# Sorted token rows of a mixture of experts: scatter of whole rows, or scatter of token numbers and indirect loads

**Profile.** How to read it: one execution, slowest core, us unless ns; L and a number is a source line. 1 busy time by engine, 2 the same in 40 slices (tenths; PEclk the granted TensorE clock), 3 DMA queues, 4 the chain that set the end, 5 groups by cost and what they waited for, 6 DMA issues and landing times. The chain is left out here.

```text
span 1993.0 us, 27558 instructions
## 1 busy us (share of the span) xinstructions
PE 1730.3 (87%) x11086; PEld 952.6 (48%) x11086; DVE 592.9 (30%) x1503; ACT 317.9 (16%) x708; POOL 176.2 (9%) x275
## 2 busy tenths in 40 slices
PE   6998776887899999999889986769878999999996
PEld 3555555665443443344345555556554344344343
DVE  2124666544211110110121536584531110111012
ACT  2121233113100000000021123331131000000001
POOL 0003023110100000000000112032010000000000
PEclk8999888897999999999989997989979999999998
DMA  8653000014999999999946330000449999999996
GB/s 348 253 211 101 17 2 1 17 43 170 372 427 428 428 428 427 428 428 427 389 174 234 148 117 1 1 2 18 180 162 389 427 427 428 428 427 427 428 427 261
DMA packets 50345, 520.81 MB, mean 261 GB/s; under 512 B 5841, under 2 KB 8017, under 8 KB 16209
## 3 DMA queue, kind: packets, MB, share of 16 engines
q1 hardware_dynamic: 46368, 511.25, 62.0%
q0 software_dynamic: 1728, 6.29, 0.8%
q10 hardware_dynamic: 2160, 2.03, 0.3%
HBM read 504.87 MB, written 14.68 MB: 261 GB/s over the span
## 5 line engine op out<-in xcount | busy, mean ns | idle before, releaser
L1719 PE MATMUL bank<-arena 128*64 128x512 f32 x2048 | 469.4, 611 | 57.4 <-DMA arena<-in_exp_w 55.7
L1719 PEld LDWEIGHTS bank<-arena 128*64 128x64 f32 x2048 | 163.0, 140 | 356.4 <-issue 356.4
L535 PE MATMUL bank<-arena 128*128 128x385 f32 x704 | 242.1, 501 | 9.8 <-ACT arena L1002 9.8
L1752 PE MATMUL bank<-arena 128*64 128x512 f32 x1024 | 226.8, 594 | 1.1 <-DVE arena L1841 1.1
L1839 DVE TENSOR_TENSOR arena<-arena,bank 128x512 f32<-128x512 f32 x32 | 22.0, 688 | 574.5 <-ACT arena L1864 574.5
L535 PEld LDWEIGHTS bank<-arena 128*128 128x128 f32 x704 | 134.7, 195 | 106.6 <-issue 20.1
L957 POOL TENSOR_TENSOR arena<-arena,const 128x256 f32<-128x256 f32 x168 | 123.5, 758 | 664.9 <-DVE arena L1327 532.1
L1726 PE MATMUL bank<-arena 128*128 128x384 f32 (+2 forms) x768 | 179.9, 384 | 1.4 <-ACT arena L1868 1.4
L1726 PEld LDWEIGHTS bank<-arena 128*128 128x128 f32 x768 | 120.9, 190 | 58.0 <-issue 24.3
L1752 PEld LDWEIGHTS bank<-arena 128*64 128x64 f32 x1024 | 70.8, 135 | 134.4 <-issue 134.4
L1899 POOL COPY arena<-arena 128x512 f32 x60 | 36.9, 615 | 829.4 <-PE bank L1719 776.0
(11 more groups left out here) (277 smaller groups left out, 1662.5 us busy)
## 6 DMA issues: line engine op xcount, KB each, us to landing
arena<-in_exp_w SPq DMA_DIRECT2D x192, 2048.0 KB, 17.3
arena<-in_w_mod SPq DMA_DIRECT2D x40, 1024.0 KB, 6.4
arena<-in_w_in SPq DMA_DIRECT2D x22, 1024.0 KB, 8.6
arena<-in_w_again SPq DMA_DIRECT2D x8, 2048.0 KB, 19.1
xrows<-arena SPq DMA_DIRECT2D x24, 256.0 KB, 6.4
arena<-in_w_out SPq DMA_DIRECT2D x8, 768.0 KB, 4.3
arena<-xrows SPq DMA_DIRECT2D x12, 512.0 KB, 6.7
arena<-in_w_rest SPq DMA_DIRECT2D x2, 1024.0 KB, 4.7
```

Source lines behind the costliest of these rows:

```text
L535: last = mm(b[:, 0:W - 2], w[:, c, j * P:(j + 1) * P], hT[:, c, 1:W - 1], start=(c == 0), stop=(c == KC - 1))
L1719: last = mm(b[HALF[j], :], Xg[:, c, j, :], unit[2 * m + j][:, c * DE:(c + 1) * DE], start=(c == 0), stop=(c == KC - 1))
L1752: last = mm(b[HALF[j], :], hidT[:, f_, j, :], unit[4 + j][:, lo:lo + 512], start=(f_ == 0), stop=(f_ == FC - 1))
```

**Starting point.**

| what | value |
|---|---|
| time, median of 3 (lowest to highest) | 1990.59 us (1988.3 to 1992.44) |
| profiled execution: its time, its span | 1994.78 us, 1993.0 us |
| TensorE matmul busy | 1730.3 us (87%) |
| VectorE, ScalarE, GpSimd busy | 592.9, 317.9, 176.2 us |
| DMA moved | 520.81 MB, mean 261 GB/s |
| matmuls of the first two expert products (L1719) | 469.4 us busy, 57.4 us idle before them, 55.7 of it ended by the DMA of expert weights |

**Reference program.**

```python
def grouped_expert_mlp(xf, e_idx, e_w, w1, w3, w2):
    flat_e = e_idx.reshape(-1)          # 384 tokens x TOP_K=2 assignments
    order = jnp.argsort(flat_e)         # sorted by expert, 32 experts
    ...
    def expert_block(args):
        x_blk, e = args                 # rows of tokens that chose expert e
        hid = jax.nn.silu(x_blk @ w1[e]) * (x_blk @ w3[e])
        return hid @ w2[e]
    ...
    y = jnp.zeros((n_tok + 1, d), xf.dtype).at[slot_tok].add(yb * slot_w[:, None])
```

**Change tried.** The mixer stage no longer clears `xrows` with zeros; it clears a list of 768 token numbers (`order`), and at its end stores the token rows in token order to `h2rows`, waiting for that store. The round scatters 4-byte token numbers to `order` with the same indirect DMAs, loads the list into SBUF, and GpSimd fetches the sorted rows from `h2rows` by six indirect loads. SyncE waits for the number scatter, issues the list load and goes on to the weights.

```diff
+        token_i = sb("token_i", TILES, I32)
+        order_i = sb("order_i", ROW_TILES, I32)
...
-        xrows = nc.dram_tensor("xrows", [ROWS, D], F32).ap()
+        h2rows = nc.dram_tensor("h2rows", [T, D], F32).ap()
+        order = nc.dram_tensor("order", [ROWS, 1], I32).ap()
...  mixer stage, SyncE
                     sp.wait_ge(sem("blank_ready"), 1)
-                    for t in range(ROW_TILES):
-                        for half in range(2):
-                            sp.dma_start(xrows[t * P:(t + 1) * P, half * 512:(half + 1) * 512], blank)\
-                              .then_inc(sem("rows_cleared"), 16)
+                    sp.dma_start(order.rearrange("(p t) o -> p (t o)", p=P), order_i[:, :]).then_inc(sem("order_cleared"), 16)
...
-                    sp.wait_ge(sem("rows_cleared"), 16 * 2 * ROW_TILES)
+                    sp.wait_ge(sem("order_cleared"), 16)
+                    for t in range(TILES):
+                        for j in range(2):
+                            pr.copied(sp, f"htok{t}{j}")
+                        sp.dma_start(h2rows[t * P:(t + 1) * P, :], h2tok[:, t, :]).then_inc(sem("h2_stored"), 16)
+                    sp.wait_ge(sem("h2_stored"), 16 * TILES)
                     sp.wait_ge(sem("first_loaded"), 64)
...  mixer stage, GpSimd and VectorE
-                    L.sig(g.memset(blank, 0.0), "blank_ready", hold=False)
+                    L.sig(g.memset(order_i[:, :], 0), "blank_ready", hold=False)
...
+                    L.step(v.tensor_copy(token_i[:, :], ck("token", TILES)), hold=False)
...  expert round, SyncE
                     for n in range(TOP_K * TILES):
-                        sp.wait_ge(sem(f"rows_stored{n}"), 16)
-                    for t in range(ROW_TILES):
-                        sp.dma_start(Xs[t], xrows[t * P:(t + 1) * P, :]).then_inc(sem(f"rows_loaded{t}"), 16)
+                        sp.wait_ge(sem(f"order_stored{n}"), 16)
+                    sp.dma_start(order_i[:, :], order.rearrange("(t p) o -> p (t o)", t=ROW_TILES),
+                                 allow_slow_non_contiguous=True)\
+                      .then_inc(sem("order_loaded"), 16)
...  expert round, GpSimd
-                            g.indirect_dma_start(xrows, bass.IndirectOffsetOnAxis(ap=rows_i[:, n:n + 1], axis=0),
-                                                 h2tok[:, t, :], None, bounds_check=ROWS - 1, oob_is_err=False)\
-                                .then_inc(sem(f"rows_stored{n}"), 16)
+                            g.indirect_dma_start(order, bass.IndirectOffsetOnAxis(ap=rows_i[:, n:n + 1], axis=0),
+                                                 token_i[:, t:t + 1], None, bounds_check=ROWS - 1, oob_is_err=False)\
+                                .then_inc(sem(f"order_stored{n}"), 16)
+                    pool.wait_ge(sem("order_loaded"), 16)
+                    for t in range(ROW_TILES):
+                        g.indirect_dma_start(Xs[t], None, h2rows,
+                                             bass.IndirectOffsetOnAxis(ap=order_i[:, t:t + 1], axis=0),
+                                             bounds_check=T - 1, oob_is_err=False)\
+                            .then_inc(sem(f"rows_loaded{t}"), 16)
```

More of the change, by code:

```diff
@@ L67 @@
                   ("cos", TS), ("sin", TS), ("att", 2 * P), ("tri", 4 * P), ("level", 2 * LEVELS * P),
-                  ("reset", 3 * 129), ("iota", SLOTS), ("rev", EPG)):
+                  ("reset", 3 * 129), ("iota", SLOTS), ("rev", EPG), ("token", TILES)):
     CK[_name] = _n
@@ L193, in build @@
         mx, sums, negm, esink, rden = take(4), take(4), take(4), take(4), take(4)
-        blank = take(512)
         sq = mixT
@@ L1900, in _ @@
                     for n in range(TOP_K * TILES):
-                        pool.wait_ge(sem(f"rows_stored{n}"), 16)
+                        pool.wait_ge(sem(f"order_stored{n}"), 16)
+                    for t in range(ROW_TILES):
+                        pool.wait_ge(sem(f"rows_loaded{t}"), 16)
                     pool.dma_reset()
@@ L1990, in constants @@
     put("iota", np.tile(np.arange(SLOTS)[None, :], (P, 1)))
+    put("token", s + P * np.arange(TILES)[None, :])
     put("rev", np.tile(np.arange(EPG, 0, -1)[None, :], (P, 1)))
```

**Estimate beforehand.** Expert rounds were taken as bound by the DMA streaming weights. Starting it some 9 us earlier, less 3 to 4 us, left about 5 us per layer: 1990.6 - 10, with a little off for friction, given as 1983 us, range 1970 to 2004.

**After the run.** Change in run time: +1.2%.

The changed kernel is slower: 2016.78 us (2014.11 to 2020.57, six runs) against 1992.62 us (1988.3 to 1995.65, six runs) of the kernel before beside it. The ratio is 1.0123, 95% interval [1.0111, 1.0135], about 24 us. The profiled execution has a span of 2018.8 us (before: 1993.0).

A forecast was written before the change was run, and what follows sets the result against it.

The forecast's parts named there:

- the time of the gathers: Layer 0's round: gathers issued at 519 to 526 us, the last landing near 538 us at the scatter's 11.4 us.
- The way to slower: Gathers share engines with 2 MB weight loads: rows near 560 us, stream stops some 10 us per layer, 2010 us; slower 0.26.
- an estimate of 514: Layer 0's round: SyncE passes on to pair 1's weights at 514 us, once the 4-byte numbers are stored.
- The list: Before the sorted rows: list load of tiny elements and six GpSimd issues, perhaps costing the engines 3 to 4 us.
- The token-order store: Before the round, where the DMA was idle: the store should hide.
- The early start of the weights: Each layer's round: weight stream starts some 9 us earlier, about 5 us per layer left after list and issue costs.

**Why the prediction was wrong.**

**The main cause.** The change let the 2 MB weight loads of pair 1 out ahead of the sorted rows, and the rows then came by GpSimd's queue as 4 KB packets in turns with 16 KB packets of weights. In 38 us of layer 0 the two queues moved 859 and 848 packets, 3.13 and 12.32 MB. Pair 1 of the experts had to wait for them and started 18.6 us later in the round than before, the three pairs of weight buffers filled, and the DMA nearly stood still for 16.4 us (27 GB/s instead of 428). With only the runs of those weights cut to 4 KB the kernel took 1986.22 us instead of 2016.78, and with the weights held back until the rows were there 1996.45 us. The Trainium skill, "DMA: Bandwidth & Descriptors", section "Queues, rings and completion order", says that each DMA engine takes turns between its queues packet by packet; the trace agrees, with 465 packets of each queue from 530 to 550 us.

**The forecast.** 1983 us, range 1970 to 2004, was forecast; 2016.78 us was measured, outside the range and on the other side.

**The step that failed** was the time of the gathers, the six indirect loads that fetch the sorted rows: "at the scatter's 11.4 us to landing ... the last is there near 538 us, just in time". They took 24.5 us (median) and the last reached TensorE after 556 us. The scatter's figure, from the kernel before, was taken from another setting. Ahead of it stood two weight loads only, 4.19 MB; by 510 us 4.10 MB of them had passed and 0.26 of the scatter's 3.15 MB, and the rest of the scatter had the engines almost to itself. While both ran, the scatter got the same small share as the gathers did later. From 506.3 to 510 us of the kernel before (packets, MB, share of 16 engines; q1 the weights, q0 the scatter):

```profile
q1 hardware_dynamic: 70, 1.15, 88.7%
q0 software_dynamic: 63, 0.26, 16.9%
```

The gathers stood against a stream that SyncE refills until the buffers are full. How long a transfer takes is not a property of the transfer: the same six gathers took 5.7 us alone, 13.2 us beside 4 MB, 24.5 us beside 12 MB (medians, layer 0).

**The way to slower was named, and was what happened.** The prediction's rival was that the gathers share the engines with the weight loads: rows near 560 us, pair 1 about 19 us late, the stream stopped for some 10 us per layer, 2010 us. Measured were 561.31 us for the start of pair 1, 18.6 us later in the round, a standstill of 16.4 us in layer 0, and 13.1 and 10.7 us lost per round. The error was to give it the smaller chance: the share of a 4 KB transfer beside the weights, which decides between the two, was taken from no row, and the stretch of the scatter shown above had it.

**What held.** SyncE goes on to the weights of pair 1 at 516.12 us, against an estimate of 514. The list is cheap: 6.6 us to landing for the number scatter, 2.8 us for the list load. The token-order store is hidden: it lands in 2.6 us, before the round, and the second mixer stage is 0.9 us longer. The early start of the weights was real as well: 55.6 us into the round SyncE's queue had moved 16.76 MB of weights, against 14.2 MB before (17.37 less the 3.15 MB of row loads in it). That is 2.5 MB or 5.9 us at 428 GB/s, where about 5 us per layer was forecast. The standstill took 16.4 us, and 5.9 - 16.4 = -10.5 us, against -13.1 us for that round; the rest was not divided further. With the weights beside the gathers cut to 4 KB runs, 15.26 MB had gone out by then, 1.0 MB or 2.4 us more than before, and that round was 2.7 us shorter than before (the other 3.3 us): less than half of the early start was left as gain.

**What is left open.** Some 3 us of layer 0's loss are not accounted for by the standstill and the early start. The first round began between 492.6 and 498.4 us in five profiled executions, in no order that follows the change; 1.4 us of the difference between the profiled executions of before and after lie there and are not explained.

**What to carry to other kernels.**

Moving a small latency-critical transfer to another queue, so that a bulk stream can go ahead, made it compete with that stream packet by packet here: 465 packets each in 20 us, 4 KB against 16 KB. Compare the run lengths of both, and ask whether the share of the bytes will follow them. Two ways out worked here: to hold back a part of the bulk stream until the critical rows are in (1990.42 us), or to cut its runs to the size of theirs (1986.22 us). Price a transfer by a row in which the same neighbours are at work on the engines, and ask whether those neighbours will run dry.

**What the runs showed that was not expected.**

- An indirect load of 128 rows of 4 KB is not slow: 1.0 us to issue, one every 1.3 us, 5.7 us to landing with the engines free (in the kernel that held the weights back).
- Scattering 768 numbers of 4 bytes took 192 packets (6.6 us to landing) where scattering 768 rows had taken 864 packets (11.4 us).
- Waiting has a second price. In the kernel after, TensorE's granted clock was 1.00 until it had waited 3.91 us for the second row tile, and fell to 0.50 (1.2 GHz) between 536 and 540 us. From 541 to 562 us, with TensorE busy 8.5 of 21 us, it was 0.50, and it was back at 1.00 only at about 565 us; a transpose of a row tile had a median of 421 ns instead of 272, and the first products of pair 1 took 15.74 us instead of 14.2 (twice 7.10). In the kernel with 4 KB runs these products took 15.74 us too, but there the DMA had work in the meantime (414 to 441 GB/s from 540 to 550 us); here it stood waiting for the buffers that they release:

```profile
541.00:562.00 21.00, 8.50 (x34) 6.47 (x36) 3.99 (x10) 2.39 (x4) 1.22 (x2) 0.50 0.67 281
562.00:577.00 15.00, 15.00 (x65) 5.03 (x61) 0.07 (x1) 0.00 (x0) 0.00 (x0) 0.90 0.38 144
```
